# Room of the parts of two projection stages, and dense parts per room, in a hybrid HGRN2 / RWKV-7 decoder layer

### Which function is being tuned?

```python
h = rmsnorm(x) ; u = h @ w_in                      # 1024 -> 5888 columns
# HGRN2 branch: 4 heads, state 128x128, chunks of 64
q, fz, i, g = split(u[:2048])
logf = log(lb + (1 - lb) * sigmoid(fz)); k = (1 - lb) * sigmoid(-fz); q = silu(q)
o_a = norm(gated_recurrence(q, k, i, logf)) * silu(g)
# RWKV-7 branch: 8 heads, state 64x64, token shift, lora decay
xm = ub + (previous(ub) - ub) * mu_shift
w = exp(-c * sigmoid(w0 + tanh(wd) @ w_decay_up)); a = sigmoid(a0 + ad @ w_aaa_up)
o_b = (groupnorm(delta_rule(r, w, k, v, kk, a)) + bonus) * g
# dense part
x = x + (sigmoid(u_ga) * (o_a @ w_a_out) + sigmoid(u_gb) * (o_b @ w_b_out)) @ w_out
x = x + relu(rmsnorm(x) @ w_up)**2 @ w_down        # 1024 -> 4096 -> 1024
y = rmsnorm(x)
```

### Which lines change?

The room of HGRN's 12 projection parts goes from 0.4 to 1.5 and that of RWKV's first 10 projection parts from 0.4 to 0.8, on TensorE, ScalarE and VectorE alike; `DENSE_PER_PART` goes from 0.65 to 0.59. No instruction is added or taken away. The credit from HGRN's projections goes from 12 x 0.4 x 0.65 = 3.1 to 12 x 1.5 x 0.59 = 10.6 dense parts, from RWKV's first 10 from 2.6 to 4.7, and that of a round with room 1.4 in the tiles from 0.91 to 0.83.

```diff
-DENSE_PER_PART = 0.65
+DENSE_PER_PART = 0.59
@@ pe_hgrn
                 m.then_inc(*inc(("f_mm", "q_mm", "g_mm")[p], b, j))
-                yield 0.4
+                yield 1.5
@@ pe_h1
             for i in range(6):
                 project(i)
-                yield 0.4
+                yield 0.8
             for i in range(6, 10):
                 project(i)
                 ...
-                yield 0.4
+                yield 0.8
```

### What did one profiled run look like?

How to read it: one execution, slowest core, us unless ns; L and a number is a source line. 1 busy time by engine, 2 the same in 40 slices (tenths; PEclk the granted TensorE clock), 3 DMA queues, 4 the chain that set the end, 5 groups by cost and what they waited for, 6 DMA issues and landing times.

```text
span 1979.8 us, 33521 instructions; the slowest of 8 cores (1944.5 to 1979.8 us)
## 1 busy us (share of the span) xinstructions
PE 1485.0 (75%) x13424; PEld 726.1 (37%) x13424; DVE 849.8 (43%) x1517; ACT 769.2 (39%) x1368; POOL 126.3 (6%) x168
## 2 busy tenths in 40 slices
PE   4645457887479997988799878878997765679945
PEld 2311443333135542333354333334452322444433
DVE  1426323346363535267544343684443264433322
ACT  3524233465343434556334346563332343510221
POOL 0221000000000000000000000000000112000000
PEclk9667556889689997988999988989997877789968
DMA  7995972279962224634322346341221869122487
GB/s 157 107 140 63 109 90 86 67 142 160 122 126 76 108 97 151 118 113 66 107 86 88 117 134 144 88 89 66 112 93 65 219 191 181 42 65 85 160 271 261
DMA packets 116356, 235.64 MB, mean 119 GB/s; under 512 B 29552, under 2 KB 89328, under 8 KB 104560
## 3 DMA queue, kind: packets, MB, share of 16 engines
q0 software_dynamic: 96336, 103.26, 33.1%
q1 hardware_dynamic: 19872, 130.26, 19.2%
HBM read 284.11 MB, written 40.57 MB: 164 GB/s over the span
## 4 chain that ended last, share of the span: by engine, by line
PE 51%; DMA 16%; DVE 14%; ACT 10%; issue 8%; POOL 1%; SPq 0%; DVEq 0%; ACTq 0%; POOLq 0%
PE ps L1022 12%; PE ps L1010 10%; PE ps L978 6%; DMA sb_xring<-w_in 5%; PE ps L586 4%; DMA sb_yring<-wbf 3%; DMA wbf<-w_b_out 2%; DMA wbf<-w_down 2%; PE ps L699 2%; PE ps L989 2%; DMA wbf<-w_up 1%; PE ps L787 1%; PE ps L863 1%; PE ps L775 1%; DVE sb_arx L1499 1%
## 5 line engine op out<-in xcount | busy, mean ns | idle before, releaser
L1010 PE MATMUL ps<-sb_hT,sb_yring 128*128 128x512 bf16 (+1 forms) x1280 | 270.7, 366 | 15.4 <-ACT sb_hT L1298 5.6
L1022 PE MATMUL ps<-sb_yring,sb_ary 128*128 128x512 bf16 (+1 forms) x1088 | 256.0, 382 | 8.9 <-DMA sb_yring<-wbf 8.2
L699 PE MATMUL ps<-sb_hT,sb_xring 128*128 128x512 bf16 (+1 forms) x560 | 124.5, 377 | 88.1 <-DMA sb_xring<-w_in 72.4
L1625 DVE TENSOR_TENSOR sb_ary<-sb_ary 128x512 bf16<-128x512 f32 (+1 forms) x160 | 95.3, 597 | 207.6 <-ACT sb_ary L1305 206.7
L1305 ACT ACTIVATE sb_ary<-ps 128x512 f32<-128x512 f32 (+1 forms) x160 | 83.0, 521 | 242.8 <-PE ps L1010 229.2
L978 PE MATMUL ps<-sb_hT,sb_yring 128*128 128x512 bf16 (+1 forms) x640 | 151.2, 389 | 20.0 <-DMA sb_yring<-wbf 9.6
L1010 PEld LDWEIGHTS ps<-sb_hT,sb_yring 128*128 128x128 bf16 x1280 | 108.0, 105 | 141.4 <-issue 51.6
L1022 PEld LDWEIGHTS ps<-sb_yring,sb_ary 128*128 128x128 bf16 (+1 forms) x1088 | 100.3, 99 | 128.0 <-issue 23.6
L1600 DVE SCALAR_TENSOR_TENSOR sb_ary<-sb_ary,ps 128x512 f32<-128x512 f32 (+1 forms) x80 | 47.4, 594 | 218.0 <-PE ps L978 165.3
L586 PE MATMUL ps<-sb_hT,sb_xring 128*128 128x512 bf16 (+1 forms) x480 | 96.0, 359 | 20.9 <-DMA sb_xring<-w_in 16.3
L699 PEld LDWEIGHTS ps<-sb_hT,sb_xring 128*128 128x128 bf16 x560 | 50.6, 107 | 162.0 <-issue 125.6
(11 more groups left out here) (272 smaller groups left out, 2357.7 us busy)
## 6 DMA issues: line engine op xcount, KB each, us to landing
sb_yring<-wbf SPq DMA_DIRECT2D x90, 1024.0 KB, 6.0
sb_xring<-w_in POOLq DMA_DIRECT2D x35, 1024.0 KB, 11.4
sb_yring<-wbf SPq DMA_DIRECT2D x40, 768.0 KB, 6.0
wbf<-w_up POOLq DMA_DIRECT2D x8, 1024.0 KB, 21.4
wbf<-w_down POOLq DMA_DIRECT2D x8, 1024.0 KB, 23.7
sb_ary<-xp POOLq DMA_DIRECT2D x16, 512.0 KB, 6.3
y_p<-sb_ary POOLq DMA_DIRECT2D x16, 512.0 KB, 4.2
sb_arx<-xp POOLq DMA_DIRECT2D x12, 512.0 KB, 5.9
```

The costliest lines, as they stand in the source:

```text
L699: m = e.matmul(pst[i % 2][:, 0:w], W[:, k, c:c + 128], h[:, k, 0:w], start=k == 0, stop=k == 7)
L1010: m = e.matmul(p, wu[:, k, (fb % 4) * 128:(fb % 4 + 1) * 128], h[:, k, 0:n], start=k == 0, stop=k == 7)
L1022: m = e.matmul(p, Y.aT[:, k, i * 128:i * 128 + r], wd[k // 8][:, k % 8, :], start=k == 0, stop=k == 15)
L1625: e.tensor_tensor(Y.aT[:, s % 16, 0:n], rl, rl, ALU.mult)._wait_ge(*on("rl", b, s)).then_inc(*inc("aT", b, s))
```

### What were the times without the change?

| | before |
|---|---|
| median of 3 runs | 1990.39 us (1984.52 to 1992.1) |
| profiled execution: time, span of its slowest core | 1981.42 us, 1979.8 us |
| spans of the 8 cores | 1944.5 to 1979.8 us |
| mean granted TensorE clock of the cores | 0.849 to 0.861 |
| TensorE matmul, VectorE, ScalarE busy | 75%, 43%, 39% |
| chain that ended last | PE 51%, DMA 16%, DVE 14%, ACT 10%, issue 8% |

### Did it help?

The changed kernel takes 1971.46 us (median), the kernel before 1990.77 us on the same chip. Some executions of every kernel run longer, with the cores of a die at a lower granted clock: the medians here count all executions, the ratios and their intervals leave these out.

The account below looks back on a forecast made before the run. TensorE was taken to bound a full period, so only filling its idle time pays. Terms of -8 us (periods 2 and 3), +4 (period 1) and -9 (period 4) sum to -13 us, or 1977 us, range 1955 to 2000.

Parts of the forecast that it names:

- The gain is behind: Key steps behind HGRN's projections: merge parts moved in front give 4 us less idling and 3 us of clock, 7 us.
- The chunks ... idle 3 us more.: HGRN's chunks: left with output and empty parts, TensorE idles 3 us more, a loss.
- Net, 4 us gained in each of periods 2 and 3: Periods 2 and 3: gains in key steps and projections less losses in chunks and tiles, 4 us gained in each.
- RWKV's projections idle 7.5 us ...; more MLP parts there give back 5 us: RWKV's projections: idle 7.5 us at a clock of 0.90; more MLP parts there give back 5 us.
- 2 us from HGRN's projections: HGRN's projections: of 3 us idle time, 2 us come back.
- About 5 tile rounds lose their dense part ... 7 us.: Tiles: about 5 rounds lose their dense part, at 1.5 us of exposed wait each, 7 us lost.
- Period 1 ... 4 us lost.: Period 1: its 30 us wait for a w_in piece behind later-starting weight conversions has less covering work, 4 us lost.
- Period 4 ... 9 us gained.: Period 4: small branch matmuls, 46 us idle in 136; about 5 more dense parts hidden there, 9 us gained.
- The way to the other side: Tiles lose dense parts and clock, period 1's wait grows 10 us and more: about 2005 us; slower given 0.17.

### Why was the prediction right, and where its terms were not?

The prediction was 1977 us, faster by 13 us; measured are 19 us, with an interval from 16 to 22. The direction and the range held. The account behind them held only in part, and that the sum came near is luck, because errors cancelled: periods 2 and 3, forecast to gain 8 us together, gained 0.3; period 1, forecast to lose 4 us, gained 8.6; and periods 4 and 5 gained 6.2 us instead of 9.

**Main cause.** The gain comes from the doubled room of RWKV's first ten projection parts. This edit alone, on the kernel before, gives the ratio 0.9905 (0.9874 to 0.9935), as much as the whole change; the change without it is slower than no change, 1.0071 (1.0049 to 1.0092). The raised room of HGRN's projections alone costs, 1.0060 (1.0034 to 1.0085); added to RWKV's room at the old rate it gains nothing (1977.24 against 1971.62 us in the same rounds). The lower rate of dense parts per room is worth nothing that the intervals can tell beside the raised HGRN room, with RWKV's room at 0.4 (1.0071 against 1.0060) or at 0.8 (0.9905 against 0.9917).

**What RWKV's room does.** The traces show two things. In the sample period 24 more dense matmuls (95 against 71) sit beside RWKV's projections for 1 to 2 us more, TensorE's idle time there falls from 21.6 to 16.5 us, and the tile and state stage behind it takes 94 us instead of 105: periods 4 and 5 are 10 to 12 us shorter with that edit alone, and 22 us with the rest of the change around it.

The filled projections are not enough by themselves: with RWKV's room at 0.8 and 0.634 dense parts per room the same 95 dense matmuls stand there, but that stage takes 55.6 us instead of 47.6, still idles 22.5 us, and periods 4 and 5 become 8 us longer. Nor does a short state stage need them: with HGRN's room alone raised it takes 93 us too.

In the full periods the dense part ends earlier, so that the final scaling on VectorE (4.87 us) no longer stands between two head pairs of the post stage: post falls from 36 to 28.5 us. Most of that is work moved and not saved: 16 dense matmuls stand there instead of 39, and 23 of them are 5 us (an estimate, from 32 in 6.91 us); TensorE's idle time in post falls by 2.5 us. Over period 2 it falls by 5.7 us, of which post gives 2.5, tiles and chains 1.8 and RWKV's projections themselves only 0.5 to 0.8, and the period becomes 5 to 6 us shorter; period 3 gains 2 us in one profile and nothing in the other. Moving the end of the dense part by the rate alone (0.67) shortened post as much and gained nothing (1.0006). So the edit is shown to be the cause, and why this order is the better one stays open.

How the 11 us of the sample period's state stage divide between fewer exposed waits and the clock was not tried apart; these windows of that stage, of the kernel after, of the change without RWKV's room and of the kernel before show both moving:

```profile
1706.00:1797.00 91.00, 73.29 (x771) 41.46 (x769) 36.24 (x58) 21.59 (x30) 4.35 (x4) 0.85 0.17 53
```

```profile
1710.00:1822.00 112.00, 83.45 (x777) 48.55 (x776) 36.62 (x60) 22.98 (x32) 4.58 (x4) 0.77 0.17 52
```

```profile
1696.00:1801.00 105.00, 81.05 (x797) 46.12 (x795) 38.32 (x62) 26.32 (x38) 4.62 (x4) 0.85 0.18 56
```

The first two have nearly the same matmuls (771 and 777), and differ by 21 us: 17.7 against 28.5 us idle, and clocks of 0.85 and 0.77. The third has 26 matmuls more and idles 24 us.

**"The gain is behind" HGRN's projections, 7 us in the key steps.** The mechanism was right and the term too large: ScalarE's loads for the merge's Tanh vanish from the key steps (one load left instead of six), and that stage with the transposes takes 22.7 us instead of 31.4, with 3.7 us idle instead of 7.1 and 4.9 us at 1.2 GHz instead of 10.7. Of the 8.7 us about 4 are 20 dense matmuls that moved away; the idle time gave 3.4 us of the 4 forecast, and the clock about 1 us of the 3 forecast, as TensorE was busy for only 6.8 us at 1.2 GHz before and for 4.2 after (half of the difference is the gain, an estimate). Replacing the Tanh by a function without a load in the kernel before confirmed the price of the loads: ratio 0.9884 and 10 us in period 2, 6.9 of them in this stage. Two of the loads of the kernel before around one Tanh (L1282), and then the one load that is left in the kernel after:

```profile
828.59 1.28 ACT L1282 ACT_TABLE_LOAD   x1
829.89 0.60 ACT L1282 ACTIVATE sb_ary<-ps 128x512 f32<-128x512 f32 x1
...
830.98 1.28 ACT L1076 ACT_TABLE_LOAD   x1
```

```profile
827.01 1.28 ACT L1076 ACT_TABLE_LOAD   x1
```

The Trainium skill, "ScalarE: Activation LUTs", section "Table sets: the hidden batching unit", says to batch ScalarE's calls by table set, and that one set holds both Ln and Exp while Tanh sits in others. The trace agrees: Ln and Exp alternate in the key steps without a load, and each of the first two Tanhs between them cost a load and another one back; after the third only Exp followed, and no load.

**"The chunks ... idle 3 us more."** The forecast took a small loss in the stage behind the key steps. This is the term that failed most. TensorE idled 5.9 us more in the chunks and HGRN's output (8.8 against 2.9), and the forecast had left out the clock: those stages ran wholly at 2.4 GHz before and spent 14.4 us at 1.2 GHz after. TensorE was busy for 11.7 of the 14.4 us, so at half speed about 6 us of work were lost, an estimate. Between the small products of the chunks the kernel before had 2 merge parts and 8 output projection parts, 88 large matmuls; the kernel after had 24 large matmuls, parts without work on TensorE, and transposes. So more than the key steps' gain was given back right behind them. Over the whole of period 2 the idle time fell by 7.7 us, but the busy time at 1.2 GHz rose from 36.7 to 52.0 us, which is some 7.6 us of work lost (an estimate, half of the difference): the clock took what the filling gave. "Net, 4 us gained in each of periods 2 and 3" was wrong by all of it: the periods changed by -0.7 and +0.4 us.

**"RWKV's projections idle 7.5 us ...; more MLP parts there give back 5 us"**, and 2 us from HGRN's projections. Both terms held: in period 2 the idle time fell by 4.2 us (13.1 to 8.9) and by 1.8 us. The 7.5 us were of a window of 49 us that ended before the stage did.

**"About 5 tile rounds lose their dense part ... 7 us."** It was counted as a loss by waits. The 1.5 us were the longest of four waits of 3.8 us together, so 0.95 us is their mean. The tiles and chains kept their idle time (16.6 and 16.4 us) and lost by the clock instead: the time at 1.2 GHz went from 7.7 to 15.4 us. They became 3.1 us shorter (156.2 to 153.1), though 31 dense matmuls, about 7 us by the same estimate, had left them. The post stage, which the forecast did not name, became 8.0 us shorter, 3.2 us of it idle time.

**"Period 1 ... 4 us lost."** The forecast had the conversions of dense weights start later, and the piece of w_in behind them come later. The period gained 8.6 us, 5.1 of them without RWKV's raised room too, and the wait for that piece became shorter. These lines are from the timeline of GpSimd's queue, kernel before and kernel after: L498 starts the six conversions of dense weights, L490 with x2 the pieces of w_in behind them.

```profile
421.49 1.74 POOL L498 DMA_DIRECT2D wbf<-w_down  x2
...
493.69 1.85 POOL L490 DMA_DIRECT2D sb_xring<-w_in  x2
```

```profile
433.87 1.74 POOL L498 DMA_DIRECT2D wbf<-w_down  x2
...
495.73 1.85 POOL L490 DMA_DIRECT2D sb_xring<-w_in  x2
```

The conversions start 12.4 us later, as forecast, but the piece behind them is started 61.9 us after the first of them instead of 72.2. In that stretch the queue of the dense weights (SyncE's) started two pieces instead of five, which fits the shorter time; it was not tried apart. TensorE's wait became 24.3 us instead of 30.0 (over the eight cores, 21.8 instead of 27.3 in the mean):

```profile
PE ps L699 <- DMA sb_xring<-w_in: 24.3, 1, 24.3
```

**"Period 4 ... 9 us gained."** Periods 4 and 5 gave 6.2 us, as the sum of two larger effects: HGRN's room with the lower rate alone made them 15.7 us longer, RWKV's room on top 21.9 us shorter.

**The way to the other side** (tiles starved, clock lost, period 1's wait growing by 10 us) came about in part: the clock was lost, in the chunks and in the tiles, while the tiles' waits and period 1's wait did not grow. A slower outcome was close by: with RWKV's room left at 0.4 the kernel took 2000 us.

### What carries over to other kernels?

When work is interleaved in program order by a credit, a change of weights does two things: it moves work into idle stages, and it shifts every later part against its partner. The second can outweigh the first, and a gain in one stage says little: the last stage became 9.5 us shorter with a rate of 0.67, and the kernel did not. Raise the room of one stage alone, and judge it by the whole time. Do not count work that left a stage as a gain; compare the idle times. Taking filler out of a stage that ran at full clock can cost its clock: count the time at the lower clock beside the idle time before calling a stage a source of free work.

### What did the runs show of the hardware?

- A switch of ScalarE's table cost 1.28 us and nothing visible besides: in the kernel before, an Exp ended at 844.02 us, the load ran from 844.04 to 845.32, and the Tanh began at 845.33.
- The clock was the hidden account. Summed over periods 0 to 5, mean of the eight cores, TensorE was at 1.2 GHz for 572 us before, for 602 us after, for 564 us in the kernel before without the merge's loads, and for 656 us with HGRN's room alone raised. In the kernel before, a wait of 6.28 us in the key steps was followed by four matmuls in 1.87 us that take 1.03 at full clock; the granted clock had fallen to 1.2 GHz during the wait. The Trainium skill, "TensorE: Matmul & The Clock Gate", section "HAM oscillation — how this bites in real kernels", says that waits between bursts of matmuls can bring the engine back to the lower clock, so that the next burst starts cold; this wait agrees. The chunks of the kernel after show more: with waits of at most 1.6 us, 8.7 us of them in 34, and small matmuls between, the clock was 0.80, and which of the two took it was not tried apart. The four matmuls before the long wait and behind it:

```profile
837.04 1.03 PE L978 MATMUL ps<-sb_oT,sb_yring 128*128 128x512 bf16 x4
...
846.07 1.87 PE L978 MATMUL ps<-sb_oT,sb_yring 128*128 128x512 bf16 x4 [6.28 <-ACT sb_ary L1282]
```

- The order alone is worth percents: with RWKV's room at 0.8, the rates 0.634 and 0.65 differ by 2.8% (1.0183 and 0.9905), with the same instructions on every engine and the same 65 table loads.
